# Attention work of a hybrid block put at two places per pair of gate units instead of three

**Profile.** How to read it: one execution, slowest core, us unless ns; L and a number is a source line. 1 busy time by engine, 2 the same in 40 slices (tenths; PEclk the granted TensorE clock), 3 DMA queues, 4 the chain that set the end, 5 groups by cost and what they waited for, 6 DMA issues and landing times.

```text
span 416.9 us, 5490 instructions
## 1 busy us (share of the span) xinstructions
PE 407.8 (98%) x2136; PEld 347.9 (83%) x2136; DVE 268.7 (64%) x282; ACT 207.8 (50%) x263; POOL 45.2 (11%) x32
## 2 busy tenths in 40 slices
PE   7999999999999999999999999999999999999993
PEld 6888888888788888888888888888888888888882
DVE  2776855565669779567588589555566566555515
ACT  5763535433556555495444465444444444444414
POOL 0064220000004314110240000000000000000001
PEclk9999999999999999999999999999999999999999
DMA  8996866566633352755336558755555566650002
GB/s 263 357 349 230 287 205 203 201 203 201 201 102 101 119 184 102 261 194 202 102 101 223 181 169 278 256 182 180 180 186 192 192 201 201 201 200 1 0 1 101
DMA packets 52321, 76.02 MB, mean 182 GB/s; under 512 B 1328, under 2 KB 38480, under 8 KB 52304
## 3 DMA queue, kind: packets, MB, share of 16 engines
q1 hardware_dynamic: 52144, 75.71, 55.0%
q10 hardware_dynamic: 160, 0.07, 0.1%
HBM read 74.73 MB, written 1.05 MB: 182 GB/s over the span
## 4 chain that ended last, share of the span: by engine, by line
PE 96%; DMA 1%; issue 1%; DVE 0%; ACT 0%; POOLq 0%; POOL 0%; DVEq 0%
PE pair L979 34%; PE pair L1011 18%; PE pair L982 17%; PE heads L1214 11%; PE work L1214 5%; PE retv L1214 5%; DMA nat_b<-x_dram 1%; PE heads L1080 1%; PE work L1099 1%; PE heads L1088 1%; PE work L1106 0%; PE retv L1127 0%; PE retv L1117 0%; PE retv L1118 0%; PE retv L1119 0%
## 5 line engine op out<-in xcount | busy, mean ns | idle before, releaser
L625 DVE TENSOR_TENSOR w_lo<-w_raw,w_hi 128x2048 fp32r<-128x2048 f32 x65 | 153.4, 2364 | 44.7 <-ACT w_hi L387 44.7
L387 ACT CAST w_hi<-w_raw 128x2048 fp32r<-128x2048 f32 x65 | 123.8, 1912 | 22.9 <-PE pair L1011 22.1
L979 PE MATMUL pair<-act_b,w_hi 128*128 128x512 f32 x320 | 80.5, 392 | 0.0
L979 PE MATMUL pair<-act_a,w_hi 128*128 128x512 f32 x256 | 71.4, 402 | 0.0
L1011 PE MATMUL pair<-w_hi,act_a 128*128 128x512 f32 x224 | 69.9, 390 | 0.0
L979 PEld LDWEIGHTS pair<-act_b,w_hi 128*128 128x128 f32 x320 | 58.1, 188 | 10.8
L979 PEld LDWEIGHTS pair<-act_a,w_hi 128*128 128x128 f32 x256 | 46.9, 189 | 10.5 <-issue 1.3
L1011 PEld LDWEIGHTS pair<-w_hi,act_a 128*128 128x128 f32 x224 | 42.1, 188 | 8.9
L982 PEld LDWEIGHTS pair<-act_b,w_lo 128*128 128x128 f32 x320 | 44.2, 190 | 3.5
L982 PE MATMUL pair<-act_b,w_lo 128*128 128x256 f32 x320 | 45.2, 282 | 0.0
L1011 PE MATMUL pair<-w_lo,act_a 128*128 128x512 f32 x112 | 43.6, 389 | 0.0
(11 more groups left out here) (137 smaller groups left out, 416.1 us busy)
## 6 DMA issues: line engine op xcount, KB each, us to landing
w_raw<-w_in_dram SPq DMA_DIRECT2D x24, 1024.0 KB, 5.1
w_raw<-w_up_dram SPq DMA_DIRECT2D x16, 1024.0 KB, 5.5
w_raw<-w_down_dram SPq DMA_DIRECT2D x16, 1024.0 KB, 4.9
w_raw<-w_ret_o_dram SPq DMA_DIRECT2D x4, 1024.0 KB, 4.9
w_raw<-w_out_dram SPq DMA_DIRECT2D x4, 1024.0 KB, 5.0
w_raw<-w_in_dram SPq DMA_DIRECT2D x4, 512.0 KB, 8.1
w_raw<-w_moba_o_dram SPq DMA_DIRECT2D x2, 1024.0 KB, 5.0
nat_b<-x_dram SPq DMA_DIRECT2D x2, 512.0 KB, 5.7
```

Source lines behind the costliest of these rows:

```text
L387: nc.scalar.copy(w_hi[:, slot, :], w_raw[:, slot, :]).then_inc(hi_made, 1)
L625: nc.vector.tensor_tensor(w_lo[:, slot, :], w_raw[:, slot, :], w_hi[:, slot, :].bitcast(F32), ALU.subtract).then_inc(lo_made, 1)
L979: nc.tensor.matmul(into[:, :], view_hi[:, k, col:col + P], moving[:, k, :, :], start=(k == 0), stop=False)
```

**Starting point.**

| what | value |
|---|---|
| median of 3 runs | 416.94 us (416.92 to 417.7) |
| profiled execution: its time, and its span | 418.5 us, 416.9 us |
| PE busy | 407.8 us (98%), 2136 matmuls |
| DVE, ACT, POOL busy | 268.7 us (64%), 207.8 us (50%), 45.2 us (11%) |
| granted PE clock over the span | 0.998 |
| PE's share of the chain that ended last | 96% |
| `make_lo` on DVE | 65 of 128x2048, mean 2364 ns |
| `make_hi` on ACT | 65 of 128x2048, mean 1912 ns |
| waits of PE | 1.2 us for the load of x and 1.1 us for `ones`, both at the start |

**Computes.**

```python
h = rms_norm(x, norm1_g)                     # x: (1, 256, 1024) float32
z = h @ w_in                                 # 7680 columns
rq, rk, rv, rg, mq, mk, mv, gr, gm = split(z)
ret = retention(rq, rk, rv)                  # 4 heads, qk 128, v 256, with decay
ret = group_rms(ret) * silu(rg)
y_ret = ret @ w_ret_o
mo = moba_attention(mq, mk, mv)              # 8 heads of 64, causal, ALiBi, one block of 256
y_moba = mo @ w_moba_o
merged = sigmoid(gr + b_r) * y_ret + sigmoid(gm + b_m) * y_moba
x = x + merged @ w_out
x = x + square(relu(rms_norm(x, norm2_g) @ w_up)) @ w_down
return rms_norm(x, normf_g)
```

**Change tried.** The odd unit of a pair runs without a stop. In the middle of an even unit PE does the transposes of the probabilities, the retention scores of this pair and the turn of the retention head of the pair before. After an even unit it does the MoBA values, the next MoBA scores and the retention values. The turn of the last head stands after the last gate unit, right before the first unit of the retention product, which takes its tiles 0 to 5 of both column halves and then tiles 6 and 7. ACT, DVE and POOL have their steps in the matching new order: the squares of a retention head now stand on ACT before the odd unit's `make_hi`, and its norm on DVE stands after the odd unit's `make_lo`.

```diff
--- before.py
+++ after.py
@@ -364,8 +364,8 @@
             for i in range(MOBA_HEADS):
                 if i:
                     scaled(O_GATE + i - 1, gates[:, 2 * i - 2:2 * i, :])
-                if i % 2 == 0:
-                    if i:
+                if i % 2:
+                    if i > 1:
                         pool.wait_ge(ret_done, i // 2)
                     power(ret_ms, i // 2 + 1, 2, ret_rstd, 2)
             scaled(O_RET - 1, gates[:, 14:16, :])
@@ -497,17 +497,20 @@
                     moba_hi(p)
                 if i > 0:
                     make_side(O_GATE + i - 1)
+                if i % 2:
+                    ret_squares(p)
                 make_hi(*unit(u + AHEAD))
                 if i % 2 == 0:
                     probs_out(p)
-                    ret_squares(p)
-                else:
-                    if p + 1 < HEAD_PAIRS:
-                        softmax(p + 1)
-                    ret_hi(p)
+                    if p:
+                        ret_hi(p - 1)
+                elif p + 1 < HEAD_PAIRS:
+                    softmax(p + 1)
 
             for u in range(U_RET, U_MOBA):
                 make_side(O_RET - 1 + u - U_RET)
+                if u == U_RET:
+                    ret_hi(HEAD_PAIRS - 1)
                 make_hi(*unit(u + AHEAD))
                 if u == U_RET:
                     sigmoids(0)
@@ -792,16 +795,16 @@
                         moba_lo(p)
                 if i > 0:
                     branch_out(O_GATE + i - 1, S_GATE + i - 1)
+                if i % 2:
+                    ret_mean(p)
+                elif p:
+                    decayed(p)
+                    ret_lo(p - 1)
                 make_lo(*unit(u + AHEAD))
-                if i % 2 == 0:
-                    ret_mean(p)
-                    ret_norm(p)
-                else:
+                if i % 2:
                     if p + 1 < HEAD_PAIRS:
                         probs_norm(p + 1)
-                    ret_lo(p)
-                    if p + 1 < HEAD_PAIRS:
-                        decayed(p + 1)
+                    ret_norm(p)
 
             gated_count = [0]
 
@@ -825,6 +828,7 @@
                 if u == U_RET:
                     o = O_RET - 1
                     branch_out(o, S_RET - 1)
+                    ret_lo(HEAD_PAIRS - 1)
                 else:
                     gated(u - 1 - U_RET + O_RET, u - 1 - U_RET, 0)
                 make_lo(*unit(u + AHEAD))
@@ -1092,6 +1096,7 @@
             def moba_values(p):
 
                 pe.wait_ge(pt_read, p + 1)
+                pe.wait_ge(rs_read, 2 * p + 2)
                 for t, (a, b) in enumerate(((0, T), (T, T + P))):
                     for h in range(2):
                         d = slice(h * MOBA_DIM, (h + 1) * MOBA_DIM)
@@ -1143,28 +1148,35 @@
                 slot, rnd = unit(U_GATE + i)
                 o = O_GATE + i
                 output_free(o)
+                if i % 2:
+                    wide_unit(slot, rnd, act_a, o % 2)
+                    continue
+                p = i // 2
                 unit_ready(slot, rnd)
                 half_wide(slot, act_a, o % 2, 0)
-                p = i // 2
-                if i % 2 == 0:
-                    moba_transposes(p)
-                    if i == 0:
-                        pe.wait_ge(out_read, O_GATE)
-                    ret_values(p)
-                else:
-                    ret_turn(p)
-                    if p + 1 < HEAD_PAIRS:
-                        ret_scores_of(p + 1)
+                moba_transposes(p)
+                if p:
+                    ret_scores_of(p)
+                    ret_turn(p - 1)
                 half_wide(slot, act_a, o % 2, 1).then_inc(units_used, 1)
-                if i % 2 == 0:
-                    moba_values(p)
-                    if p + 1 < HEAD_PAIRS:
-                        moba_scores(p + 1)
-
-            for u in range(U_RET, U_MOBA):
+                if i == 0:
+                    pe.wait_ge(out_read, O_GATE)
+                moba_values(p)
+                if p + 1 < HEAD_PAIRS:
+                    moba_scores(p + 1)
+                ret_values(p)
+            ret_turn(HEAD_PAIRS - 1)
+
+            output_free(O_RET)
+            unit_ready(*unit(U_RET))
+            for tiles in (range(0, 6), range(6, 8)):
+                for n in range(2):
+                    ins = half_wide(U_RET % SLOTS, act_b, O_RET % 2, n, (rt_lo, 0, 2) if n == 0 else None, tiles)
+            ins.then_inc(units_used, 1)
+            for u in range(U_RET + 1, U_MOBA):
                 o = O_RET + u - U_RET
                 output_free(o)
-                wide_unit(*unit(u), act_b, o % 2, (rt_lo, 0, 2) if u == U_RET else None)
+                wide_unit(*unit(u), act_b, o % 2)
 
             for u in range(U_MOBA, U_OUT):
                 slot = u % SLOTS
```

**Effect.** The kernel needs nearly the same time, 0.20% more.

The changed kernel takes 417.90 us (median of 13 runs, 417.57 to 418.61), the kernel before 417.09 us (median of 13, 416.88 to 417.85). The ratio is 1.0020, its 95% interval 1.0013 to 1.0027: 0.8 us slower.

A forecast was written before the change was run, and what follows sets the result against it. The prediction took TensorE (PE) to bound the stage. It summed 416.94 + 1.1 for the last turn's wait - 0.1 for fewer stops = 417.9 us, and with a little for the probabilities 418.0 us, range 417.0 to 419.2 us.

The forecast's parts named there:

- TensorE bounds the stage: In the changed stage, TensorE is 98% busy, so the change pays only by removing its work or gaps.
- fewer stops of TensorE between products: Between TensorE's products in this stage, four stops fewer save at most 0.3 us, likely 0.1 us.
- the last norm: Before the last retention turn, the norm is ready at 6.9 us, TensorE at 5.8 us: about 1.1 us wait.
- the other three turns: Retention turns before the last: with 4.1 us more work ahead of them, they should be free.
- the split of the first retention unit: At the retention product's start, tiles 0 to 5, about 4.2 us, cover the last high and low parts.
- the probabilities: Before their transposes, later softmax leaves some tenths of a us of slack; could cost a little three times.
- slower by over 0.2%: Whole kernel: the outcome given the highest chance, 0.58, against 0.28 for within 0.2% and 0.14 for faster.
- the strongest way to the other side: Stops drain TensorE some 0.3 us each and the last norm is timely: about 415.9 us; faster by over 0.2%: 0.14.

**Why the prediction was right, and which of its sizes were off.**

The main cause of the measured outcome, 0.8 us slower, is one wait of TensorE: 0.68 us ahead of the last retention turn, for a norm on VectorE that the change had put behind the low part of the weights. With that one norm put ahead of the low part, and all else left as changed, the kernel took 417.17 us (11 runs) where the kernel before took 417.10 us beside it; with the norm put 2.3 us later still, it took 420.22 us.

- Right: the prediction said that TensorE bounds the stage, so moving work pays only if it takes matmul time or gaps away. No matmul was taken away, and the other engines' order showed only where TensorE had to wait.
- Right: it said that fewer stops of TensorE between products are worth next to nothing (0.1 us in the sum, 0.3 us at most). With the wait mended the kernel took 65.64 us from the first transposes to the second unit of the retention product, the kernel before 65.62 us. It had counted four stops fewer; they are three, nine in place of twelve, since the last turn is a stop of its own. The traces show no cost of a stop beyond its own matmuls: what follows a low group starts 0.95 us behind it, whether it is a plain product (170.29 to 171.24 us) or transposes (128.51 to 129.46 us).
- Right in mechanism, too long in size: it said that the last norm, now behind the high and the low part of a weight unit, makes TensorE wait 1.1 us ahead of the last turn. The wait measured 0.68 us. Both terms of that difference were off. Counted from the start of the last values matmul, TensorE could have started the turn at 6.02 us (173.08 + 0.95 - 168.01) and not at 5.8, since the first high group of the odd unit took 2.04 us (168.25 to 170.29). The prediction had put the 1.84 us of a group behind plain products there and left out the tail of the attention matmuls. And the norm let the turn start at 6.70 us (174.71 - 168.01) and not at 6.9: the squares 1.61 us (forecast 1.64), the high part 1.83 us (1.9), the low part 2.29 us (2.4), the norm and the turn's start 0.97 us (1.0). 6.70 less 6.02 is the 0.68 us.
- Right: it said that the other three turns, with a half unit, transposes and scores ahead of them, don't wait, and that the split of the first retention unit covers the last high and low parts. No wait stands there in the trace, and the split done alone in the kernel before gave 417.20 us beside 417.10 us, which is no difference.
- Wrong, without effect on the sign: it gave the probabilities, whose softmax now comes later, only some tenths of a us of slack, and added about 0.1 us. The slack was 1.9 us: they were ready at 127.53 us (126.52 + 1.01), and the transposes started at 129.46 us, 0.95 us behind the low group, with no wait. About 0.8 us of the difference is the last step, the four scalings on VectorE, which took 1.83 us in the kernel before and 1.01 us here; why they are shorter stands in the last section. The rest stays open, since the prediction doesn't give its count. From the timeline of the changed kernel:

```profile
126.52 1.01 DVE L752 TENSOR_SCALAR scratch<-scratch,prob_inv 128x128 f32<-128x128 f32 x4
...
128.51 1.11 PE L986 MATMUL pair<-act_a,w_lo 128*128 128x256 f32 x8
...
129.46 0.82 PE L1092 MATMUL heads<-ident,scratch 128*128 128x128 f32 x6
```

These errors partly cancelled, and that is luck: the sum started from 416.94 us for the kernel before, 0.15 us under the 417.09 us measured beside the changed one, and had the wait 0.4 us too long. 417.09 us and 0.68 us for the wait give 417.77 us; 418.0 was forecast and 417.90 measured. The remaining 0.1 us is no more than the interval of the difference (0.5 to 1.1 us) leaves open. Nor is the outcome that the prediction held likeliest, slower by over 0.2%, settled: the ratio of 1.0020, 1.0013 to 1.0027, lies on that line. One sum was off as well: four stops at 0.3 us off 416.94 us make 415.7 us for the strongest way to the other side, and not 415.9.

**What to carry to other kernels.**

Where one engine is always busy, joining its interruptions gains only what an interruption costs beyond its own work; here that was nothing (65.64 against 65.62 us), and the first thing to ask is which result now has less time to get ready. In a loop that is shifted by a stage, look at the last round by itself: the three turns inside had 4.1 us more to get ready than the one at the end (from the last values matmul to the turn 120.64 to 130.77 us, against 6.02 us without the wait). Where work for a far-off unit and a step of the near chain share a queue, put the near step first in that last round: it cost the weights nothing here and gave back 0.7 us.

**What the runs showed of the hardware that I had not expected.**

**The clock around a wait of 3 us.** In the profiled execution of the kernel with the last norm 2.3 us later (one more subtraction ahead of it), the last turn started 3.01 us late, at 177.53 us. The granted clock of TensorE fell from full to half, 2.4 to 1.2 GHz, while it still waited: it was 1.00 from 177.00 to 177.20 us and 0.50 from 177.20 to 177.50 us. By stretches (us, busy of each engine, granted clock, DMA share, GB/s):

```profile
168.00:174.00 6.00, 6.00 (x34) 5.20 (x33) 3.73 (x4) 3.26 (x7) 1.99 (x2) 1.00 0.87 312
174.00:177.00 3.00, 0.69 (x6) 0.48 (x5) 2.93 (x4) 0.58 (x1) 0.00 (x0) 1.00 0.62 253
177.00:178.00 1.00, 0.47 (x2) 0.47 (x3) 1.00 (x2) 0.00 (x0) 0.00 (x0) 0.60 0.53 23
178.00:179.00 1.00, 1.00 (x6) 0.90 (x5) 0.07 (x1) 0.32 (x1) 0.85 (x1) 0.50 0.61 233
179.00:180.00 1.00, 1.00 (x4) 0.81 (x3) 0.69 (x1) 1.00 (x2) 0.43 (x1) 0.50 1.05 406
180.00:181.00 1.00, 1.00 (x5) 0.77 (x5) 0.00 (x0) 1.00 (x1) 0.00 (x0) 0.69 0.99 383
181.00:182.00 1.00, 1.00 (x8) 0.92 (x8) 0.89 (x1) 0.98 (x2) 0.00 (x0) 1.00 0.01 4
```

From the turn to the first low group behind it TensorE needed 3.30 us (177.53 to 180.83) instead of the 1.83 us of the kernel with the norm put first (174.10 to 175.93): 1.5 us lost on top of the wait, and that execution took 422.03 us, 1.7 us over the highest of the other three. Those have no trace, but their granted clock over the whole span was 0.995 to 0.996, against 0.991 in the profiled one, and 420.01 to 420.34 us is the kernel before, 417.10 us, plus the wait, with nothing left for half clock. The wait of 0.68 us in the changed kernel left the clock at 1.00. The Trainium skill, page "TensorE: Matmul & The Clock Gate", section "HAM oscillation — how this bites in real kernels", warns that gaps in a kernel can put the engine back to its lower clock; the trace agrees, and shows it in one execution of a kernel and, by the times, not in the others.

**Of VectorE and GpSimd, the one that starts second is held up.** In the kernel before, GpSimd's multiply of 128x512 (POOL) started 0.16 us behind VectorE's low part and took 3.27 us; the low part took its usual 2.28 us, and the scaling of the probabilities, started while that multiply still ran, took 1.83 us:

```profile
141.72 2.28 DVE L625 TENSOR_TENSOR w_lo<-w_raw,w_hi 128x2048 fp32r<-128x2048 f32 x1
...
141.88 3.27 POOL L359 TENSOR_TENSOR gates<-branch,rstd_row 128x512 f32<-128x512 f32 x1 [5.60 <-DVE branch L630]
...
144.12 1.83 DVE L749 TENSOR_SCALAR scratch<-scratch,prob_inv 128x128 f32<-128x128 f32 x4
```

Where the same multiply started first, it took 1.28 us and the low part 3.17 us, in the same kernel:

```profile
147.76 1.28 POOL L359 TENSOR_TENSOR gates<-branch,rstd_row 128x512 f32<-128x512 f32 x1 [2.61 <-DVE branch L630]
148.02 3.17 DVE L625 TENSOR_TENSOR w_lo<-w_raw,w_hi 128x2048 fp32r<-128x2048 f32 x1 [0.34 <-ACT w_hi L387]
```

In the changed kernel the multiply is nearly over when the low part starts, and takes 1.30 us; the scaling takes 1.01 us. In exchange the power of GpSimd on 128x2 starts 0.12 us behind the low part and takes 2.83 us instead of 0.69 us. Nothing waited for it, since the norm stands behind that low part anyway. From the timeline of the changed kernel:

```profile
122.95 1.30 POOL L359 TENSOR_TENSOR gates<-branch,rstd_row 128x512 f32<-128x512 f32 x1 [64.81 <-DVE branch L633]
...
124.09 2.31 DVE L628 TENSOR_TENSOR w_lo<-w_raw,w_hi 128x2048 fp32r<-128x2048 f32 x1 [1.14 <-ACT w_hi L387]
...
124.21 2.83 POOL L349 TENSOR_TENSOR rstd<-ms,neg_half 128x2 f32<-128x2 f32 x1
```

So the order of the starts decides which of the two pays. VectorE was busy for 264.0 us in the changed kernel and for 268.7 us in the kernel before, and the time shows none of it, since TensorE bounds the stage. That the overlap is the cause is read from these traces alone; it was not tested by itself.
